# A gated-state recurrence in chunks: two heads as 64-column blocks, 64x64 products, the transpose carried beside the inverse, the next pass prepared inside the current one

### What is the reference?

```python
def step(state, inp):
    r_t, w_t, k_t, v_t, kk_t, b_t = inp
    sa = jnp.einsum('bhvk,bhk->bhv', state, kk_t)
    state = (state * w_t[:, :, None, :] - sa[..., None] * b_t[:, :, None, :]
             + v_t[..., None] * k_t[:, :, None, :])
    return state, jnp.einsum('bhvk,bhk->bhv', state, r_t)
```

### Which lines change?

The two heads are kept as 64-column blocks on their own partition halves, and each product is issued as two 64x64 products, one per half (`heads`). The inversion no longer transposes at every level; it carries the transpose `tur` beside the inverse `upd`, with one product and one merge more per group and level. The r and k projections, the low-rank gates and the elementwise preparation of the next pass stand inside the current pass: the projections ahead of the inversion, the elementwise work between its levels and between chunks, the v projection in the first four chunks, the score blocks behind the outputs. `kr`, the bonus and the gate have two buffers, weights load matrix by matrix, and the four passes are written out where a loop ran three of them.

```diff
--- before.py
+++ after.py
...
-            kr = f("kap_r", [NCH, 2, P])
-            ki, ni, vb, kh, nh = (g(NCH, P) for _ in range(5))
-            vt, kht, nht = (g(NCH, P) for _ in range(3))
...
+            o, oc, osq, var = (g(H) for _ in range(4))
+            ki, ni, kh, nh, vt, kht, nht, tur, ye, us = (g(NCH, CR) for _ in range(10))
+            ak, an = g(NCH, 2, CR), g(NCH, 2, CR)
...
+                def heads(bk, c0, lhs, rhs_, start=True, stop=True):
+                    for r in rows:
+                        ins = pe.matmul(bk[r, c0:c0 + rhs_[r].free_size()], lhs[r], rhs_[r], start=start, stop=stop)
+                    return ins
...
+                def turn(n, k):
+                    src, bk = ((xs[:, 2, :], 2), (nh, 4), (kh, 5))[k]
...
+                    for i in range(NCH):
+                        ins = heads(bank[bk], i * CR, ch(src)[:, i, :] if k == 0 else src[:, i, :], self.con("id64"))
+                    ins.then_inc(S["tr"], 1)
...
+                def invert(n, between):
+                    for lv in range(5):
+                        for g_ in range(2):
+                            at(pe, n, "tur", 2 * lv + g_ + 1)
+                            for q in range(4):
+                                ins = heads(bank[g_], q * CR, an[:, 4 * g_ + q, 0, :], tur[:, 4 * g_ + q, :])
+                            ins.then_inc(S["y"], 1)
...
+                            if lv < 4:
+                                for q in range(4):
+                                    ins = heads(bank[g_], q * CR, upd[:, 4 * g_ + q, :], ye[:, 4 * g_ + q, :])
+                                ins.then_inc(S["wt"], 1)
+                            for q in range(4):
+                                ins = heads(bank[2 + g_], q * CR, ye[:, 4 * g_ + q, :], upd[:, 4 * g_ + q, :])
+                            ins.then_inc(S["w"], 1)
+                        between(lv)
...
+                def recur(n, between):
+                    at(pe, n, "am", 4)
+                    at(pe, n, "tok", 3)
...
+                            at(pe, n - 1, "m0", 1)
+                        heads(bank[0], 0, kr[n % 2][:, i, 0, :], st[:, i, :], start=False).then_inc(S["c1"], 1)
+                        heads(bank[2], 0, kht[:, i, :], vt[:, i, :], stop=False)
+                        between(i, 0)
+                        at(pe, n, "rh", i + 1)
+                        heads(bank[1], 0, upd[:, i, :], rhs[:, i % 2, :]).then_inc(S["c2"], 1)
+                        if i + 1 < NCH:
+                            heads(bank[0], 0, ak[:, i + 1, 0, :], vt[:, i + 1, :], stop=False)
+                        between(i, 1)
+                        at(pe, n, "u", i + 1)
+                        heads(bank[2], 0, nht[:, i, :], us[:, i, :], start=False).then_inc(S["c3"], 1)
...
-                    self.invert_pe(pe, W, S, an[:, :, 0, :], upd, tur, ye, 5, False)
...
-                        pe.matmul(bank[6][:, 0:P], ak[:, i, 0, :], vt[:, i, :], start=True, stop=False)
-                        pe.matmul(bank[6][:, 0:P], kr[:, i, 0, :], st[:, i, :], start=False, stop=True).then_inc(S["c1"], 1)
-                        if not last:
...
+                for n in range(NPASS):
+                    more = n + 1 < NPASS
+                    turn(n, 1)
+                    turn(n, 2)
+                    if more:
+                        for m, k in ((K_, 3), (R_, 4)):
+                            at(pe, n, "am", k)
+                            pe.wait_ge(WM[m], 16 * ((n + 1) // 2 + 1))
+                            project(n + 1, m, range(KT))
                         low_rank(n + 1)
-                    W(pe, "osq", 1)
-                    pe.matmul(bank[7][:], self.con("ones64"), osq, start=True, stop=True).then_inc(S["m2"], 1)
-                    if not last:
-
-                        for k in range(2 * KT, 3 * KT):
-                            project(n + 1, k)
-                    W(pe, "mx", 1)
-
-                loops(pe, body)
+
+                    def in_levels(lv):
+                        if more and lv == 0:
+                            key_sum(n + 1)
+
+                    def in_chunks(i, k):
+                        if more and i < 4:
+                            if i == 0 and k == 0:
+                                at(pe, n + 1, "raw", 2)
+                                pe.wait_ge(WM[V_], 16 * ((n + 1) // 2 + 1))
+                            project(n + 1, V_, [2 * i + k])
+
+                    invert(n, in_levels)
+                    recur(n, in_chunks)
+                    outputs(n)
+                    if more:
+                        bonus_sum(n + 1)
+                        scores(n + 1, 0)
+                    mean(n)
+                    if more:
+                        scores(n + 1, 1)
...
-                    plus, minus = self.con("half"), self.con("nhalf")
-                    for dst, src, sign, dec in ((kh, k2, plus, pe_), (nh, b, minus, pe_), (kr[:, :, 0, :], kk, plus, pm),
-                                                (kr[:, :, 1, :], xs[:, 0, :], plus, pt), (ki, k2, plus, pin), (ni, b, minus, pin)):
-                        for g in range(2):
-                            dve.scalar_tensor_tensor(dst[:, :, g * CR:(g + 1) * CR], ch(src), sign[:, g:g + 1], ch(dec[:]),
-                                                     ALU.mult, ALU.mult).then_inc(S["bd"], 1)
...
+                    if more:
+                        shift(n + 1)
+                    for lv in range(5):
+                        for g_ in range(2):
+                            if lv < 4:
+                                merge(n, lv, g_, True)
+                            merge(n, lv, g_, False)
+                        if more:
+                            (scan, before, to_end, key_gate, key_scaled)[lv](n + 1)
...
```

More of the change, by code:

```diff
@@ new lines, in rwkv_stage @@
+            st, ptl, rhs = f("state", [NCH + 1, CR]), f("chunk_decay", [2, NCH]), f("rhs", [2, CR])
+            kr2 = f("kap_r_odd", [T])
+            kr = [t[:, 0:T].rearrange("p (a b c) -> p a b c", a=NCH, b=2) for t in (lraw, kr2)]
+            xs = g(3, H)
+            sg, a, rs, cs, ex, te = (g(H) for _ in range(6))
+            pt, pin, pm, pe_ = (g(H) for _ in range(4))
+            kk, k2, b, rkb = (g(H) for _ in range(4))
+            gs, bon = g(2, H), g(2, H)
+            o, oc, osq, var = (g(H) for _ in range(4))
@@ L976, in rwkv_stage @@
+            WM = [self.sem(c, f"rwkv_w{m}_landed") for m in range(3)]
+            WL = self.sem(c, "rwkv_lora_landed")
             block = c.enter_context(nc.Block())
@@ L978, in rwkv_stage, with at @@
             bank = self.bank
[L979 to L988, removed]
+            rows = [slice(0, CR), slice(CR, P)]
+            par = lambda n, k: self.parc("rwkv", 10 * (n >> 1) + k)
+            R_, K_, V_ = 0, 1, 2
+            proj_bank = lambda n, m: bank[((3, 2, 0) if n == 0 else (7, 6, 7))[m]]
+            lo_bank = lambda n, m: bank[(4, 5, 1 if n == 0 else 6)[m]]
+            def at(e, n, name, k):
+                e.wait_ge(S[name], n * K[name] + k)
             lru_sync, lru_pool, lru_pe, lru_act, lru_dve = self.lru_parts(c)
@@ L996, in _, with weights, lora @@
                 sp.wait_ge(Z["lz"], 1)
-                with sp.Fori(0, 2) as p:
-                    for m in range(3):
-                        sp.dma_start(w[:, m, :, :], win[:, :, bass.ds(p * P + m * DA, P)]).then_inc(Z["w"], 16)
+                def weights(p, m):
+                    sp.dma_start(w[:, m, :, :], win[:, :, p * P + m * DA:p * P + m * DA + P]).then_inc(WM[m], 16)
+                def lora(p):
                     for m, (name, r0, r1) in enumerate((("rwkv_w2", 0, 32), ("rwkv_a2", 32, 64), ("rwkv_g2", 64, 128))):
-                        sp.dma_start(lw[r0:r1, m, :], self.i[name][:, bass.ds(p * P, P)]).then_inc(Z["w"], 16)
-                    sp.wait_ge(S["proj"], p * 6 + 6)
-                    self.pass_gate(sp)
+                        sp.dma_start(lw[r0:r1, m, :], self.i[name][:, p * P:p * P + P]).then_inc(WL, 16)
+                for m in (K_, R_):
+                    weights(0, m)
+                lora(0)
+                weights(0, V_)
+                at(sp, 1, "proj", 1)
+                weights(1, K_)
+                at(sp, 1, "proj", 2)
+                weights(1, R_)
+                at(sp, 1, "lo", 3)
+                lora(1)
+                at(sp, 1, "proj", 3)
+                weights(1, V_)
             @block.gpsimd
@@ new lines, in project, with low_rank @@
+                def project(n, m, kts):
+                    for kt in kts:
+                        ins = pe.matmul(proj_bank(n, m)[:], w[:, m, kt, :], self.hT[:, kt, (n & 1) * H:(n & 1) * H + H],
+                                        start=kt == 0, stop=kt == KT - 1)
+                    if kts[-1] == KT - 1:
+                        ins.then_inc(S["proj"], 1)
+                def low_rank(n):
+                    pe.wait_ge(WL, 48 * (n // 2 + 1))
+                    for m in range(3):
```

(233 more changed lines are left out.)

387 lines of the change are left out of this document (158 added, 229 removed).

### What does the profiler show before the change?

One profiled execution on the slowest core, in us unless ns is written; L12 is line 12 of the kernel. 1 busy time (PEld: TensorE's weight loads), 2 busy tenths in 40 slices (PEclk: granted clock), 3 DMA queues, 4 the chain that ended last, 5 costly groups with the idle time before them and its releaser, 6 DMA issues. The chain is left out here.

```text
span 1631.9 us, 16988 instructions
## 1 busy us (share of the span) xinstructions
PE 1413.6 (87%) x6191; PEld 873.9 (54%) x6191; DVE 586.1 (36%) x1102; ACT 444.8 (27%) x750; POOL 108.6 (7%) x160
## 2 busy tenths in 40 slices
PE   7996968879786999999999998699969999999950
PEld 4445647466474554857658667355534545454520
DVE  3346172351721004454364553243332111111217
ACT  4354243332431024424244153021111111111102
POOL 0000000000000001001010010000021222212100
PEclk9997989989786999999999998699979999999985
DMA  5200010000002001000010020350058989889807
GB/s 195 57 0 0 1 41 0 0 0 0 1 1 69 22 8 32 1 26 13 0 39 0 0 103 1 122 180 38 26 183 292 328 320 333 307 320 314 319 35 311
DMA packets 114537, 164.76 MB, mean 101 GB/s; under 512 B 12246, under 2 KB 97724, under 8 KB 109244
## 3 DMA queue, kind: packets, MB, share of 16 engines
q1 hardware_dynamic: 105276, 147.36, 25.9%
q0 software_dynamic: 9216, 16.80, 2.7%
HBM read 155.74 MB, written 25.17 MB: 111 GB/s over the span
## 5 line engine op out<-in xcount | busy, mean ns | idle before, releaser
L716 PE MATMUL bank<-hT_or_x,gdn_w 128*128 128x512 f32 x384 | 175.4, 594 | 2.1 <-ACT gdn_raw L615 2.1
L1383 PE MATMUL bank<-rt_w_out,mixT 128*128 128x512 f32 x256 | 117.8, 612 | 5.4 <-DMA rt_w_out<-w_out 5.4
L1731 PE MATMUL bank<-w_gate_up_early,ex_xt 128*128 128x512 f32 x256 | 115.1, 603 | 1.8 <-DVE ex_xt L1842 1.8
L1731 PE MATMUL bank<-mixT,ex_xt 128*128 128x512 f32 x256 | 112.5, 592 | 0.0
L716 PEld LDWEIGHTS bank<-hT_or_x,gdn_w 128*128 128x128 f32 x384 | 68.6, 190 | 68.2 <-issue 64.6
L1805 ACT ACTIVATE ex_xt<-bank 128x512 f32<-128x512 f32 x32 | 19.1, 598 | 275.2 <-PE bank L1725 275.2
L1032 PE MATMUL bank<-hT_or_x,rwkv_w 128*128 (+1 forms) x192 | 91.0, 593 | 0.0
L1731 PEld LDWEIGHTS bank<-w_gate_up_early,ex_xt 128*128 128x128 f32 x256 | 49.4, 194 | 64.2 <-issue 64.2
L1731 PEld LDWEIGHTS bank<-mixT,ex_xt 128*128 128x128 f32 x256 | 48.6, 190 | 61.2 <-issue 61.2
L1880 DVE COPY ex_hid_t<-bank 128x256 f32<-128x256 f32 x32 | 13.6, 424 | 187.7 <-PE bank L1736 187.7
L1383 PEld LDWEIGHTS bank<-rt_w_out,mixT 128*128 128x128 f32 x256 | 48.2, 195 | 59.4 <-issue 53.6
(11 more groups left out here) (381 smaller groups left out, 2274.2 us busy)
## 6 DMA issues: line engine op xcount, KB each, us to landing
w_gate_up_early<-moe_w_gate SPq DMA_DIRECT2D x16, 1024.0 KB, 5.7
w_gate_up_early<-moe_w_up SPq DMA_DIRECT2D x16, 1024.0 KB, 10.3
w_down_early<-moe_w_down SPq DMA_DIRECT2D x16, 1024.0 KB, 12.1
mixT<-moe_w_gate SPq DMA_DIRECT2D x16, 1024.0 KB, 5.7
mixT<-moe_w_up SPq DMA_DIRECT2D x16, 1024.0 KB, 10.3
ex_w_down<-moe_w_down SPq DMA_DIRECT2D x16, 1024.0 KB, 12.1
fin_y<-expert_rows SPq DMA_DIRECT2D x8, 1024.0 KB, 13.5
gdn_w<-w_in SPq DMA_DIRECT2D x12, 512.0 KB, 3.9
```

Source lines behind the costliest of these rows:

```text
L716: ins = pe.matmul(self.bank[b0 + half][:], wqkv[:, m, kt, :], self.hT[:, kt, half * HALF:(half + 1) * HALF], start=kt == 0, stop=kt == KT - 1)
L1383: ins = pe.matmul(bank[2 * (i % 2) + half][:], self.mixT[:, kt, i * P:(i + 1) * P], wo[:, kt, half * HALF:(half + 1) * HALF], start=kt == ...
L1731: ins = pe.matmul(bank[gb][:], xt[:, b, kt, :], W[w][0][:, kt, :], start=kt == 0, stop=kt == KT - 1)
```

### How fast was the old version?

| | |
|---|---|
| time, median of three runs | 1630.51 us (1629.33 to 1630.97) |
| profiled execution, own time | 1633.73 us |
| its span | 1631.9 us |
| TensorE busy (matmul) | 1413.6 us, 87% of the span |
| VectorE / ScalarE busy | 586.1 us, 36% / 444.8 us, 27% |
| mean granted TensorE clock | 0.928 of full speed |

### Faster or slower?

Run time went down by 6.2%.

| | before | after |
|---|---|---|
| median of four runs | 1630.74 us (1629.33 to 1631.23) | 1529.49 us (1528.05 to 1529.90) |
| ratio to before, 95% interval | | 0.9379 (0.9363 to 0.9395) |
| profiled execution, own time / span | 1633.73 / 1631.9 us | 1529.90 / 1528.1 us |
| TensorE busy | 1413.6 us, 87% | 1344.8 us, 88% |
| VectorE / ScalarE busy | 586.1 / 444.8 us | 543.1 / 406.2 us |

What follows compares the result with a forecast made beforehand. The prediction took TensorE to bound the mixer, busy for 80.6 of a pass's 98.3 us. It summed 90 us from three passes, 10 from the first preparation and 22 from the last pass to 122, giving 1508 us, range 1480 to 1542.

Steps and rivals of the forecast that it cites:

- The steady pass: Each of three passes: 98.3 us falls to some 68, 30 us less each, 90 together.
- the last pass: Last pass, 83 us with its preparation: inversion shrinks by 14 and chunk loop by 8 at a lower clock, 22 us less.
- The rate of a pair: Pairs of 64x64 products, one per head: halves overlap, 0.115 us a pair, read from three pairs of the outputs before.
- The first preparation: Preparation of the first pass: half the decayed-key operations and no extra copies, an estimated 10 us less.
- bubbles at the gates: Steady pass, at the two table-bound gates: idle time that takes 65 us of products to some 68.
- the inversion at 15 us: Inversion of a steady pass: 112 pairs make 12.9 us, 15 with waits, where it took 29.0.
- the chunk loop at 19: Chunk loop of a steady pass: sheds 8 of its 16 projection products, 7 us, from 26.1 to about 19.
- the outputs at 3: Outputs of a steady pass, as pairs of 64x64 products: 3 us of the 65.
- The rest: Other steady-pass products, 28 us: r and k projections 14, seven single 512-column products 6, scores 4, turns 4.
- The way to a slower kernel: Small products leave TensorE at half clock for whole passes: 65 us becomes 130, time about 1720 us; chance of slower 0.04.

### Why was the prediction right, and where it missed?

The prediction was 1508 us in a range of 1480 to 1542; the kernel took 1529.49. Direction and mechanism held. The steady pass was sized too short, and the gain of the last pass came out near its number by two misses that cancel.

**The main cause.** TensorE bounded the pass, and two 64x64 products on the two partition halves (a pair) overlap. Issuing the same products with all of one half ahead of the other gave 55 of the 101 us back, the largest part, though that order still leaves some overlap and part of the 55 us is a lower clock behind the longer outputs. The outputs show the overlap at one and the same clock: 5.2 us with the halves alternating, 10.0 us with one half after the other. Eight full 128x128 block products took 2.0 us before, eight pairs take 1.1. Putting the next pass's elementwise work behind the chunk loop gave back 27, and transposing at each level 7; all three together gave back 88, and the pass was then 99.7 us long, against 98.3 before the change. A kernel that keeps the full 128x128 block products and moves only the preparation was not run. The Trainium skill, in "TensorEngine Tiling (Array Packing)", section "Tiling Modes", says that different tiles load weights and multiply in parallel; this case agrees, with 1.10 us for eight pairs in the changed kernel and 1.54 us with the halves in turn.

**The rate of a pair.** The prediction read 0.115 us from three pairs of the outputs before. A level with 24 pairs then came out at 3.03 us, that is 0.126 us a pair with its waits, and eight transposed pairs took 0.9 us. This step held.

**The first preparation.** Predicted were 10 us less. From the start of the first projection to the transposes that open the first inversion the time went from 52.1 us (98.0 to 150.1) to 42.3 (98.8 to 141.1), 9.8 us less, and VectorE's busy time in it from 41.5 to 32.3 us, as fewer decayed-key operations would have it. This step held.

**The last pass.** Predicted were 22 us less, 14 in the inversion and 8 in the chunk loop. From the transposes that open its inversion to the mixer's end it went from 72.2 to 52.5 us, 19.7 less. But the inversion, with the transposes at its start, went from 27.3 to 19.2 us, 8 less (2.9 of the 19.2, from 361.42 to 364.28, go to transposes of keys that lay ahead of the inversion before), and the chunk loop from 30.2 to 17.9, 12 less. The sum held by luck: one term was taken too large and the other too small.

**The steady pass, the step that failed.** "Some 68 for a pass", 30 us less in each of three. Measured were 74.6, 73.2 and 71.7 us (starts at 142.00, 216.58, 289.77 and 361.42), 25 us less on average, so 90 became 76. The 68 were 65 us of terms and 3 us for bubbles at the gates. Three terms were too small: the inversion at 15 us measured 19.9 in the first pass (1.1 of it a 512-column product that the prediction counted elsewhere), the chunk loop at 19 measured 22.9, and the outputs at 3 measured 5.2 (3.9 in the two later passes). The rest was taken at 28 us and measured 26.7.

- The inversion was sized by its products, with waits of 2 us, and the 3 us for the gates did not cover the rest. ScalarE's gate work stood ahead of the copy that the inversion's first level needs and held TensorE for 2.15 us, and in the first two passes the products behind it ran slower. With the second gate, a copy and the squares moved behind that level, and the table load left where it was, the kernel took 1522.77 us, 6.7 us less between the medians and 9.6 by the ratios to before, and the second pass's inversion 16.6 us. The Trainium skill, in "ScalarE: Activation LUTs", section "What ACT_TABLE_LOAD costs", gives about 1283 ns for a load; the trace agrees with 1.28 us.
- The chunk loop was sized by taking the removed products from a loop that had been filled with them in every chunk. In the changed kernel four chunks hold two products of the v projection each, more than their waits can cover, and four hold none; there the granted clock fell, which stretched the last chunks and then the outputs. With one such product in every chunk it took 1521.17 us, 8.3 us less between the medians and 10.4 by the ratios, at a clock of 1.00. These two moves were not run together; added up they give 15 to 20 of the 21 us by which the prediction was short.

**The way to a slower kernel.** It had the small products leave TensorE at its half clock for whole passes. The granted clock of a whole pass was 0.91; the lower level came behind stretches in which TensorE waited, and it cost a few microseconds a pass: the outputs of the first pass took 5.2 us at 0.51, and 3.1 at 1.00 with the products of the v projection spread over the chunks.

### What carries over to other kernels?

Where two independent small problems share the partitions, keep them as blocks on their halves and issue their products in turn from half to half: the order of issue alone was worth 55 us here. When preparation is moved under other work, look at what each engine has in its queue ahead of the copy that TensorE waits for, and move behind it what can wait: here a gate, a copy and the squares, while the table load stayed (7 to 10 us). Spread filler products evenly over a chain of short dependent steps; bunched at its start they lengthen the first steps and leave the last ones idle, at a lower clock (8 to 10 us).

### What was not expected of the hardware?

With all products of one half issued ahead of the other half's, products of the next group on the first half started while the last three records of earlier issued products on the second half had yet to start (260.97 us ahead of 261.03), so a change of half in the queue gives some overlap by itself. The Trainium skill, in "TensorE: Matmul & The Clock Gate", section "Part 3: Packing small matmuls — row/col tiling", says that products start and end in the order of the program; the starts recorded here differ from it across halves and decide for this case, while the ends are modelled and can't tell.

The granted clock fell behind chunks in which TensorE ran a few small products and waited between them, and in the first pass then stood at 0.51, near the 1.2 GHz level, through 5.2 us of outputs without a gap: the price of the idle steps was paid mostly by the work behind them. In the two later passes it rose within the outputs, which took 3.9 us. With one product of the v projection in each chunk it stood at 1.00, the 2.4 GHz level, through loop and outputs.
